# WKV input stage: the norm of k with tokens on the partitions, and spread back by products

## What was changed

The squares of k go to a tile of their own. Their sums over the heads are formed with tokens on the partitions, as 128x8 (four slots of tokens, two heads), by four products with two columns each. VectorE adds 1e-12 and inverts this small tile at the head of a pair, before the scans, and ScalarE takes the root between its copies of the turned tiles. TensorE turns the roots to 8x128 ahead of the transposes of a, ScalarE copies them to SBUF, and four products with a constant 8x512 tile, made once, spread them over the 64 channels of each head. VectorE reads the result from PSUM when it makes `kk`. The ring has one use more for each pair.

```diff
@@ phase_rwkv_in: the ring's order
     for n in range(PAIRS + 1):
-        SEQUENCE += [(n, "norm")] if n < PAIRS else []
+        SEQUENCE += [(n, "sums")] if n < PAIRS else []
         SEQUENCE += [(n - 1, x) for x in TURNS] if n >= 1 else []
-        SEQUENCE += [(n, "bonus")] if n < PAIRS else []
+        SEQUENCE += [(n, "norm"), (n, "bonus")] if n < PAIRS else []
         SEQUENCE += [(n + 1, x) for x in LOGITS] if n + 1 < PAIRS else []
...
-        inv, kds = sb("inv", [P, T]), sb("kds", [P, OWN])
+        ksq, kds = sb("ksq", [P, T]), sb("kds", [P, OWN])
+        inv, lying, spread = sb("inv", [P, N_SUMS]), sb("lying", [N_SUMS, P]), sb("spread", [N_SUMS, N_SUMS, HD])
...
+            elif name == "sums":
+                eng.wait_ge(laid, n + 1)
             elif name == "norm":
-                eng.wait_ge(inv_chain, 2 * n + 1)
+                eng.wait_ge(kk_done, 2 * n + 2)
@@ TensorE
+            def stand(n):
+                pe.wait_ge(root_done, n + 1)
+                pe.transpose(bank(n, "sums")[0:N_SUMS, P:2 * P], inv[:, :], g.ident).then_inc(stood, 1)
+
...
+                    if name == "turn_a" and between is not None:
+                        between()
...
+                free(n, "sums")
+                pe.wait_ge(sq_done, n + 1)
+                for c in range(SLOTS):
+                    last = pe.matmul(bank(n, "sums")[:, 2 * c:2 * c + 2], ksq[:, P * c:P * c + P], g.head_ones[:, 0:P:HD],
+                                     start=True, stop=True)
+                last.then_inc(b_full, 1)
+                if n >= 1:
+                    turns(n - 1, lambda: stand(n))
+                else:
+                    stand(n)
+                    pe.wait_ge(marked, 1)
                 free(n, "norm")
-                pe.wait_ge(sq_done, n + 1)
-                pe.matmul(bank(n, "norm"), g.head_ones, inv[:, :], start=True, stop=True).then_inc(b_full, 1)
-                if n >= 1:
-                    turns(n - 1)
+                pe.wait_ge(laid, n + 1)
+                for c in range(SLOTS):
+                    last = pe.matmul(bank(n, "norm")[:, P * c:P * c + P],
+                                     spread[:, 2 * c:2 * c + 2, :].rearrange("p h w -> p (h w)"), lying[:, :],
+                                     start=True, stop=True)
+                last.then_inc(b_full, 1)
                 if ahead:
                     proj(n + 1, 1)
@@ ScalarE
+            def root(n):
+                act.wait_ge(inv_chain, 2 * n + 2)
+                act.activation(inv[:, :], inv[:, :], ACT.Sqrt).then_inc(root_done, 1)
+
+            def lay(n):
+                act.wait_ge(stood, n + 1)
+                if n >= 1:
+                    act.wait_ge(b_full, use(n - 1, "norm") + 1)
+                act.activation(lying[:, :], bank(n, "sums")[0:N_SUMS, P:2 * P], ACT.Copy).then_inc(laid, 1)
+
...
                 for x, name in enumerate(TURNS):
+                    if n + 1 < PAIRS and name == "turn_a":
+                        root(n + 1)
+                    elif n + 1 < PAIRS and name == "turn_v":
+                        lay(n + 1)
...
-                act.activation(inv[:, :], k_[:, s, :], ACT.Square, scale=g.v("k_k")[:, n:n + 1]).then_inc(sq_done, 1)
+                    act.wait_ge(b_full, use(n - 1, "sums") + 1)
+                act.activation(ksq[:, :], k_[:, s, :], ACT.Square, scale=g.v("k_k")[:, n:n + 1]).then_inc(sq_done, 1)
                 if n >= 1:
                     take_turned(n - 1)
+                else:
+                    root(n)
+                    lay(n)
...
-                act.wait_ge(inv_chain, 2 * n + 2)
-                act.activation(inv[:, :], inv[:, :], ACT.Sqrt).then_inc(root_done, 1)
@@ VectorE, at the head of a pair, before the scans
+                dve.wait_ge(b_full, use(n, "sums") + 1)
+                if n >= 1:
+                    dve.wait_ge(stood, n)
+                dve.tensor_scalar(inv[:, :], bank(n, "sums")[:, 0:N_SUMS], 1e-12, None, ALU.add).then_inc(inv_chain, 1)
+                dve.wait_ge(inv_chain, 2 * n + 1)
+                dve.reciprocal(inv[:, :], inv[:, :]).then_inc(inv_chain, 1)
                 dve.wait_ge(b_act, ACT_TAKES[n, "own_wa"])
@@ VectorE, behind the scans
-                dve.wait_ge(b_full, use(n, "norm") + 1)
-                dve.tensor_scalar(inv[:, :], bank(n, "norm"), 1e-12, None, ALU.add).then_inc(inv_chain, 1)
-                dve.wait_ge(inv_chain, 2 * n + 1)
-                dve.reciprocal(inv[:, :], inv[:, :]).then_inc(inv_chain, 1)
...
-                dve.wait_ge(root_done, n + 1)
+                dve.wait_ge(b_full, use(n, "norm") + 1)
...
-                                             in1=inv[:, 0:hi - lo], op0=ALU.mult, op1=ALU.mult).then_inc(kk_done, 1)
+                                             in1=bank(n, "norm")[:, 0:hi - lo], op0=ALU.mult, op1=ALU.mult).then_inc(kk_done, 1)
```

More of the change, by code:

```diff
@@ L1082, in phase_rwkv_in @@
     sq_done, root_done, inv_chain, kk_done = sem("rw_sq_done"), sem("rw_root_done"), sem("rw_inv"), sem("rw_kk_done")
+    marked, stood, laid = sem("rw_marked"), sem("rw_stood"), sem("rw_laid")
+    N_SUMS = 2 * SLOTS
     cum_f, cum_b, cum_done, before = sem("rw_cum_f"), sem("rw_cum_b"), sem("rw_cum_done"), sem("rw_before")
@@ L1184, in logits, with turns @@
                 last.then_inc(b_full, 1)
-            def turns(n):
+            def stand(n):
+                pe.wait_ge(root_done, n + 1)
+                pe.transpose(bank(n, "sums")[0:N_SUMS, P:2 * P], inv[:, :], g.ident).then_inc(stood, 1)
+            def turns(n, between=None):
                 s = n % 2
@@ L1273, in _ @@
                 if n >= 1:
-                    act.wait_ge(kk_done, 2 * n)
-                act.activation(inv[:, :], k_[:, s, :], ACT.Square, scale=g.v("k_k")[:, n:n + 1]).then_inc(sq_done, 1)
+                    act.wait_ge(b_full, use(n - 1, "sums") + 1)
+                act.activation(ksq[:, :], k_[:, s, :], ACT.Square, scale=g.v("k_k")[:, n:n + 1]).then_inc(sq_done, 1)
                 if n >= 1:
                     take_turned(n - 1)
+                else:
+                    root(n)
+                    lay(n)
                 act.wait_ge(before, n + 1)
@@ L1295, in _ @@
         def _(pool):
+            pool.tensor_copy(spread[:, :, :], g.ident[0:N_SUMS, 0:N_SUMS].unsqueeze(2).to_broadcast([N_SUMS, N_SUMS, HD]))\
+                .then_inc(marked, 1)
             for n in range(PAIRS):
```

## What the kernel has to compute

```python
def rwkv_branch(rw, shifted, s0_f, s0_b, p):
    xx = (rw + p['mu_shift'] * (shifted - rw)).astype(f32)
    r, wlf, wlb, k, v, alf, alb, glo = jnp.split(xx, ...)
    w_logit = p['w0'][:, None, None, :] + jnp.einsum('dblr,drc->dblc', jnp.tanh(jnp.stack([wlf, wlb])), p['w2'])
    decay = jnp.exp(-jnp.exp(-jax.nn.softplus(-w_logit.astype(f32)) - 0.5))
    a = jax.nn.sigmoid(p['a0'][:, None, None, :] + jnp.einsum('dblr,drc->dblc', jnp.stack([alf, alb]), p['a2']))
    kk = to_heads(k * p['k_k'])
    kk = kk * lax.rsqrt(jnp.sum(kk * kk, axis=-1, keepdims=True) + 1e-12)
    k_dir = k[None] * (1 + (a - 1) * p['k_a'])
    ...
    y, s = wkv7_scan(both(rh), to_heads(per_dir(decay)), to_heads(per_dir(k_dir)), both(vh), both(kk), ...)
    k_mean = to_heads(0.5 * (k_dir[0] + k_dir[1]))
    bonus = jnp.sum(rh * k_mean * p['r_k'], axis=-1, keepdims=True) * vh
```

## Where the time went without the edit

| what | value |
|---|---|
| median of 3 runs | 1205.1 us (1200.36 to 1206.6) |
| the profiled execution's own time, span of its slowest core | 1216.8 us (the eight cores 1191.5 to 1216.8) |
| TensorE matmul busy over the span | 928.9 us, 76% |
| VectorE busy | 575.7 us, 47% |
| ScalarE busy | 273.6 us, 22% |
| GpSimd busy | 262.5 us, 22% |
| this stage on core 0 | first projection at 431.7 us, last transpose at about 642.5 us |
| reciprocal of the norm, 128x512 on VectorE | 3.35 us for each pair |

### One profiled run, no edit

The page is one execution under the profiler, slowest core; times in us unless marked ns, Lnnn a source line. Parts: engine busy times, 40 slices in busy tenths (PEclk is TensorE's granted clock), DMA queues, the critical chain, the costliest instruction groups (busy, mean ns, idle before and its releaser), DMA issues. The chain is left out here.

```text
span 1216.8 us, 15880 instructions; the slowest of 8 cores (1191.5 to 1216.8 us)
## 1 busy us (share of the span) xinstructions
PE 928.9 (76%) x6529; PEld 591.8 (49%) x6529; DVE 575.7 (47%) x889; ACT 273.6 (22%) x498; POOL 262.5 (22%) x213
## 2 busy tenths in 40 slices
PE   5879998796788689988954879704784586779996
PEld 2457776663444344444423554304784586334442
DVE  0549899623598437667660127971113543110001
ACT  0053223213322126545641000000110012110001
POOL 1064433203273004222220007941002000000000
PEclk9778889969888799999875889957887798989998
DMA  9422222074662514546338779327958603955681
GB/s 282 154 80 71 69 71 86 18 250 99 235 171 101 182 45 142 166 136 203 87 85 254 226 234 324 114 78 152 195 83 170 109 3 115 345 243 175 246 310 70
DMA packets 154632, 187.99 MB, mean 155 GB/s; under 512 B 114624, under 2 KB 132352, under 8 KB 147008
## 3 DMA queue, kind: packets, MB, share of 16 engines
q1 hardware_dynamic: 154560, 186.98, 51.1%
HBM read 162.02 MB, written 24.94 MB: 154 GB/s over the span
## 5 line engine op out<-in xcount | busy, mean ns | idle before, releaser
L138 PE MATMUL rw_pa<-h,rw_w 128*128 128x512 f32 (+1 forms) x384 | 132.1, 503 | 5.3 <-PEq L2231 5.3
L246 PE MATMUL ada_ps<-ada_w,ada_wide 128*128 128x512 f32 x192 | 97.1, 666 | 30.1 <-DMA ada_w<-in_w_ada 30.1
L510 DVE SCALAR_TENSOR_TENSOR cv_acc<-cv_pad,vec,cv_acc 128x512 f32<-128x512 f32 (+1 forms) x96 | 111.1, 1157 | 3.4
L138 PEld LDWEIGHTS rw_pa<-h,rw_w 128*128 128x128 f32 x384 | 66.1, 201 | 65.2 <-issue 65.2
L130 PE MATMUL cv_ps<-h_hi,cv_w_hi 128*128 128x512 f32 x192 | 83.7, 436 | 12.0 <-POOL h_lo L381 10.8
L114 POOL TENSOR_TENSOR cv_w_lo<-cv_w_raw,cv_w_hi 128x1024 fp32r<-128x1024 f32 x24 | 66.0, 2752 | 122.2 <-ACT cv_w_hi L110 122.2
L145 PE MATMUL ff_pu<-up_w,h 128*128 128x512 f32 x176 | 79.2, 605 | 8.9 <-DMA up_w<-in_w_gu 6.0
L130 PE MATMUL cv_ps<-h_hi,cv_w_lo 128*128 128x512 f32 x192 | 81.0, 422 | 0.0
L130 PE MATMUL cv_ps<-h_lo,cv_w_hi 128*128 128x512 f32 x192 | 80.9, 422 | 0.0
L246 PEld LDWEIGHTS ada_ps<-ada_w,ada_wide 128*128 128x128 f32 x192 | 40.1, 214 | 80.4 <-issue 77.0
L145 PEld LDWEIGHTS ff_pu<-up_w,h 128*128 128x128 f32 x176 | 33.6, 194 | 52.8 <-issue 42.7
(11 more groups left out here) (342 smaller groups left out, 1794.4 us busy)
## 6 DMA issues: line engine op xcount, KB each, us to landing
ada_w<-in_w_ada SPq DMA_DIRECT2D x12, 2048.0 KB, 14.2
up_w<-in_w_gu SPq DMA_DIRECT2D x11, 2048.0 KB, 12.2
mo_w<-in_w_m SPq DMA_DIRECT2D x8, 2048.0 KB, 10.1
rw_w<-in_w_rkv SPq DMA_DIRECT2D x8, 1664.0 KB, 7.0
cv_w_raw<-in_w_xbc SPq DMA_DIRECT2D x24, 512.0 KB, 3.4
dn_w<-in_w_down SPq DMA_DIRECT2D x11, 1024.0 KB, 6.7
dt_z_w<-in_w_z SPq DMA_DIRECT2D x4, 2048.0 KB, 14.1
mx_w<-in_w_ro SPq DMA_DIRECT2D x4, 2048.0 KB, 21.0
```

What stands on the lines that cost most here:

```text
L138: last = pe.matmul(out, w[:, k, :], x[:, k, cols], start=(k == 0), stop=(k == KD - 1))
L246: last = pe.matmul(self.ps[:, n % self.banks, :], self.wide[:, k, :], wt[:, k, :], start=(k == 0), stop=(k == KD - 1))
L510: dve.scalar_tensor_tensor(out=dst, in0=src, scalar=wi, in1=dst, op0=ALU.mult, op1=ALU.add)\
```

## Expected

TensorE was taken to set the WKV-input stage's pace, except for one wait. Clock -3 us, last pair -3 and first pair +4 summed to -2 us: 1203 us predicted, between 1195 and 1212.

## Measured

Change in run time: +3.0%.

The changed kernel takes 1242.5 us (median of 4 runs, 1237.7 to 1248.9) against 1205.5 us before: a ratio of 1.030, with a 95% interval of 1.025 to 1.035. It is slower by 37 us, far outside the range of 1195 to 1212 us. On the chip of the experiments some executions were disturbed, so those kernels are compared by the ratio of undisturbed runs, not by medians.

What follows compares the result with a forecast made beforehand.

Steps and rivals of the forecast that it cites:

- the one on the clock: Projections behind TensorE's wait in the WKV-input stage: splitting the wait lets some pairs win back 1.4 us, 3 us in all.
- The wait before: Transposes of v wait for the bank VectorE frees by its 0.67 us addition: 4.75 us in one pair, 2.96 in the next.
- the old chain: From the end of v's mixing to the second projection: 4.2 us to VectorE's release, another 0.95 us after, 5.2 us in all.
- so a pair gains nothing directly: Per pair, the new chain to the second projection sums to 5.2 us, the same as the chain it replaces.
- The operations of the new chain: Two 128x8 operations about 0.2 us each, table load 1.28, root about 0.25, eight spreading products about 1.1, plus turning and copies.
- The first pair: Its second projection must now wait for root and spreading: a loss of about 4 us.
- The last pair: No projection hides anything there; of VectorE's 3.75 us idle for the root, 3 us counted as gained.
- The rival named for a slower time: Weight-bound small products and costlier engine hand-overs: 1.3 us lost in each of seven pairs, 1212 us; chance of slower 0.23.

## Looking back

### Why the prediction was wrong

The step that failed is the one on the clock: the prediction counted 3 us won back at TensorE's clock, because the wait was to be split in two, and the runs show some 23.5 us lost to it.

The main cause: with the change TensorE falls to its lower clock level, 1.2 GHz, in all seven pairs of heads that have a dense projection behind the wait. This second projection, that of k, then takes 8.6 to 10.2 us in place of 7.0, so by estimate its first 3 to 6 us run at half clock. With products that nobody reads put into the two waits, and the stage's own work as it was, the clock stayed at full level in the filled pairs and the stage fell from 242.7 to 216.9 us; the ratio to the kernel before went from 1.030 to 1.006. So 25.8 us of the stage's time were the clock. The kernel before, filled in the same way, gained 2.3 us, from 209.6 to 207.3. The 33 us that the stage lost are thus 25.8 - 2.3 = 23.5 us of clock and 9.6 us of longer chain and added products, give or take about 1 us, as one pair of each filled kernel still lost clock. The stage is measured in one execution of each kernel, over eight cores; the 33 us lie within the interval of the ratio, which is 30 to 42 us.

The Trainium skill, page "TensorE: Matmul & The Clock Gate", section "HAM oscillation — how this bites in real kernels", tells of a loop in which a wait in each turn brings the lower clock back, so that the return to the full clock is paid in every turn and not once. The changed kernel's trace agrees in that the return is paid in each of the seven pairs, 8.6 to 10.2 us for the second projection in place of 7.03.

Step by step, as the prediction had it:

- The wait before was put down to VectorE's 0.67 us addition, which frees the bank behind the scans. That was right. (In ordinary pairs the wait was 2.96 us; in one pair, where the mixing of v takes longer, it was 4.75. The second projection is that of k, the third that of v.) From the end of v's mixing to the second projection the prediction counted 5.2 us for the old chain, from the pair with the 4.75 us wait, and 5.2 us for the new one, "so a pair gains nothing directly". In ordinary pairs the old chain took 5.0 us, and the new one 6.5 us at full clock (with products in its waits, 7.4 us from the end of the third projection, of which the first 0.9 are the end of the mixing). So an ordinary pair loses 1.5 us. Only the pair with the long mixing of v comes out even, at 7.4 us against 7.7 (the kernel before with its waits filled, on the two cores where the clock held in that pair).
- The operations of the new chain were priced well: 0.17 and 0.20 us for the two on 128x8 (predicted about 0.2 each), 1.28 and 0.21 us for table load and root, 1.15 us for the spreading products at full clock (predicted 1.1). Left out was the order on ScalarE: in ordinary pairs the table load waited for the copies of two turned tiles, 1.2 us after the inverse was ready, and that is most of the 1.5. With root and turned roots moved ahead of those copies, the ratio to the kernel before was 1.005 (0.999 to 1.010).
- On the clock the sign was wrong, and this is the step that failed. The prediction had seen one projection of 8.48 us behind the 4.75 us wait and counted 3 us won back, "as the new wait is split in two". The waits of an ordinary pair add up to 3.1 us now and 2.96 before, so splitting them saved nothing, and the second projection went from 7.03 us in most pairs to 8.6 to 10.2 in all seven, and the spreading products, which the change places behind the wait, ran at half clock too, 2.07 us.
- The first pair was to lose 4 us, waiting for root and spreading: from the projection of r that it makes ahead to the third projection it took 16.8 us on core 6, from 12.5 before, 4.3 more. The number is near, by luck: 2.8 us of it are the wait and the new products, and 1.5 us the second projection at the lower clock (8.57 us, from 7.03). On three other cores the pair lost 5.7 to 6.0 us.
- The last pair was to gain 3 us. On core 6 the end of the stage, from the last projection on, went from 29.3 to 28.2 us, a gain of 1.2. VectorE no longer idles 3.29 us for the root there (3.75 on core 0), but it idles 3.81 us for GpSimd's sum, then 1.17 us for the spread norm and 0.87 us for ScalarE's exponentials.
- The rival named for a slower time was small products bound by their weights at 0.2 us or more each, with costlier hand-overs, 1.3 us for each of seven pairs and 1212 us in all. Such products did not come about: the eight instructions of the two-column products took 0.95 us, 0.12 us each. But its price was near what the chain cost with the clock held, 1.5 us for an ordinary pair and a ratio of 1.006, for another reason, the order on ScalarE.

What is not settled: why the clock falls in all of these stretches and mostly held in the old ones, where on six of eight cores one ordinary pair fell too. Two things changed together, the length of the stretch between dense products (5.9 to 9.0 us) and what TensorE does in it. Making the wait of the kernel before 3.4 us longer, with no product added, brought the fall as well, so a long wait is enough. It is not needed: with root and turned roots first, the wait was 1.24 us, and the clock still fell in such pairs on five of eight cores. It did so behind a pair with a 2.85 us wait, in which it had fallen on all eight. But no such wait is needed either: in the first pair of the changed kernel the three waits between the projections were 0.29, 0.74 and 0.45 us, the stretch 3.6 to 4.5 us, and the second projection took 8.6 to 10.1 us on all eight cores. The longest single wait is thus no measure of whether the clock holds.

### What to carry to other kernels

Where dense products follow a stretch of waits and small ones, read the granted clock across the stretch before and after: the price of a longer chain is its own length plus what the work behind it loses to the clock, here 1.5 us for each ordinary pair against some 3.7 (25.8 us over seven pairs). Read several turns of the loop and several cores: the kernel before already showed a slower projection behind an ordinary wait of 2.95 us, not only behind the one of 4.75. When work is moved to another place in an engine's program, add what stands ahead of it there: the root waited 1.2 us behind two copies on ScalarE. To find out whether the clock is the cause, fill the wait with products that nobody reads: if the kernel gets faster by doing more, and the granted clock stays up, it is.

### What the runs showed of the hardware

- In the changed kernel with root and turned roots taken first, the same instructions with the same 1.24 us wait kept the granted clock at 1.00 on three cores and let it fall to 0.50 on the other five in one execution. All eight had fallen in the pair with the long mixing of v, behind a wait of 2.85 us: where the projection behind it took 8.6 us, the clock held in the three pairs after it, and where it took 9.6 to 9.8 us, it fell again in each of them. The stage took 210 us on the first kind and 218 to 220 on the second.
- In the first pair of the changed kernel the granted clock fell behind waits of at most 0.74 us, with only two-column products, one turning and the spreading products between them. On core 6 it was 1.00 from 450 to 452 us, 0.77 from 452 to 454 and 0.50 from 454 to 456.
- The table load of the root, 1.28 us, did not always start at the same point. In the same kernel, on core 0 it started at 485.77 in one pair, ahead of the inverse that the root needs (VectorE's inverse began at 487.23), and in a later one at 562.09, after 1.76 us of waiting for the inverse. Only in the second case is it part of the chain.
- At the granted clock of 0.50 the eight instructions that spread the norm took 2.07 us, at 1.00 they took 1.15. The sixteen instructions of a projection took up to 10.15 us on core 6 where they began at 0.50, and 7.03 at 1.00.
